# Token rows go to the experts and come back by indirect DMA through HBM, with a reordered routing

**Trace summary.** How to read it: one execution, slowest core, us unless ns; L and a number is a source line. 1 busy time by engine, 2 the same in 40 slices (tenths; PEclk the granted TensorE clock), 3 DMA queues, 4 the chain that set the end, 5 groups by cost and what they waited for, 6 DMA issues and landing times.

```text
span 1953.4 us, 26596 instructions
## 1 busy us (share of the span) xinstructions
PE 1820.1 (93%) x8715; PEld 1505.8 (77%) x8715; DVE 1551.1 (79%) x1920; ACT 1130.3 (58%) x1266; POOL 64.6 (3%) x138
## 2 busy tenths in 40 slices
PE   6897669899998999988999999999999999999996
PEld 6586458778888687786788888888888888888885
DVE  5777875576776776755798988989889899898897
ACT  5232334353443025342777877878778688787775
POOL 4010001000001000011000000000000000000000
PEclk9998889999998999998999999999999999999998
DMA  7364334445655454534798998989989989899893
GB/s 231 118 228 146 134 129 140 130 144 179 221 183 169 139 193 173 185 118 173 285 378 313 376 355 336 369 330 364 378 308 374 365 336 376 307 374 360 334 373 144
DMA packets 187902, 501.36 MB, mean 257 GB/s; under 512 B 8728, under 2 KB 56232, under 8 KB 186552
## 3 DMA queue, kind: packets, MB, share of 16 engines
q1 hardware_dynamic: 183152, 486.57, 68.6%
q0 software_dynamic: 3680, 12.62, 1.9%
q10 hardware_dynamic: 1000, 1.27, 0.3%
HBM read 488.89 MB, written 11.53 MB: 256 GB/s over the span
## 4 chain that ended last, share of the span: by engine, by line
PE 82%; DVE 10%; ACT 2%; issue 2%; DMA 1%; POOL 0%; ACTq 0%; DVEq 0%; POOLq 0%; SPq 0%
PE ps L785 22%; PE ps L787 21%; PE ps L786 21%; PE ps L841 3%; PE ps L821 3%; DVE w_lo L672 2%; DVE arena L552 2%; PE ps L1165 1%; PE ps L788 1%; PE ps L1197 1%; PE ps L789 1%; PE ps L790 1%; PE ps L1107 1%; DMA ring<-in_w_in 1%; ACT w_hi L669 1%
## 5 line engine op out<-in xcount | busy, mean ns | idle before, releaser
L785 PE MATMUL ps<-w_hi,x_hi 128*128 128x512 f32 x1296 | 516.5, 399 | 33.8 <-DVE w_lo L672 21.9
L787 PE MATMUL ps<-w_hi,x_lo 128*128 128x512 f32 x1296 | 508.3, 392 | 0.0
L786 PE MATMUL ps<-w_lo,x_hi 128*128 128x512 f32 x1296 | 508.0, 392 | 0.0
L693 DVE TENSOR_TENSOR w_lo<-ring,w_hi 128x1024 fp32r<-128x1024 f32 x294 | 342.0, 1224 | 7.6 <-DVE a_lo L2188 5.1
L672 DVE TENSOR_TENSOR w_lo<-ring,w_hi 128x2048 fp32r<-128x2048 f32 x97 | 221.7, 2291 | 124.9 <-ACT w_hi L669 121.5
L785 PEld LDWEIGHTS ps<-w_hi,x_hi 128*128 128x128 f32 x1296 | 245.9, 190 | 89.3 <-issue 24.2
L690 ACT ACTIVATE w_hi<-ring 128x1024 fp32r<-128x1024 f32 x288 | 289.0, 1056 | 28.5 <-PE ps L787 28.5
L785 PE MATMUL ps<-w_hi,a_hi 128*128 128x512 f32 x696 | 276.4, 397 | 21.3 <-DVE a_lo L1881 9.4
L669 ACT ACTIVATE w_hi<-ring 128x2048 fp32r<-128x2048 f32 x97 | 185.5, 1915 | 187.9 <-PE ps L787 117.5
L786 PEld LDWEIGHTS ps<-w_lo,x_hi 128*128 128x128 f32 x1296 | 246.1, 190 | 51.4 <-issue 1.7
L787 PEld LDWEIGHTS ps<-w_hi,x_lo 128*128 128x128 f32 x1296 | 245.4, 189 | 52.2
(11 more groups left out here) (294 smaller groups left out, 1958.4 us busy)
## 6 DMA issues: line engine op xcount, KB each, us to landing
ring<-in_moe_w_gate_up SPq DMA_DIRECT2D x107, 1024.0 KB
trigT<-in_moe_w_gate_up SPq DMA_DIRECT2D x64, 1024.0 KB
ring<-in_moe_w_down SPq DMA_DIRECT2D x40, 1024.0 KB
v<-in_moe_w_gate_up SPq DMA_DIRECT2D x32, 1024.0 KB
trigT<-in_moe_w_down SPq DMA_DIRECT2D x32, 1024.0 KB
ring<-in_w_in SPq DMA_DIRECT2D x28, 1024.0 KB
memT<-in_moe_w_gate_up SPq DMA_DIRECT2D x24, 1024.0 KB
memT<-in_moe_w_down SPq DMA_DIRECT2D x24, 1024.0 KB
```

Of the source, the lines that this page charges most:

```text
L693: self.eng.tensor_tensor(lo, src, hi.bitcast(F32), ALU.subtract).then_inc(low_done[self.who], 1)
L785: pe.matmul(o, hi, w_h, start=start, stop=False)
L786: pe.matmul(o, hi, w_l, start=False, stop=False)
L787: return pe.matmul(o, lo, w_h, start=False, stop=stop)
```

**Starting point.**

| what | value |
| --- | --- |
| time, median of 3 | 1958.62 us (1957.79 to 1960.18) |
| profiled execution | 1955.14 us, span 1953.4 us |
| TensorE busy | 1820.1 us (93%) |
| VectorE busy | 1551.1 us (79%) |
| ScalarE busy | 1130.3 us (58%) |
| GpSimd busy | 64.6 us (3%) |
| DMA | 501.36 MB, mean 257 GB/s |
| chain that ended last | TensorE 82%, VectorE 10%, ScalarE 2%, issue 2%, DMA 1% |

**Computes.**

```python
def moe_swiglu(x, router_w, router_b, w_gate_up, w_down):
    ...
    logits = (t @ router_w).astype(jnp.float32) + router_b.astype(jnp.float32)
    top_vals, top_idx = lax.top_k(logits, TOP_K)
    top_w = jax.nn.softmax(top_vals, axis=-1)
    gates = jnp.sum(jax.nn.one_hot(top_idx, N_EXPERTS, dtype=jnp.float32) * top_w[..., None], axis=1)
    out = jnp.zeros((bsz * s, d), jnp.float32)
    for e in range(N_EXPERTS):
        out = out + gates[:, e:e + 1] * swiglu(t, w_gate_up[e], w_down[e]).astype(jnp.float32)
    return out.astype(x.dtype).reshape(bsz, s, d)
```

**Modification.** In HBM there is a new buffer `expert_rows` of 18 blocks of 128 rows. GpSimd clears 17 of them by DMA during the first layer's dense mixer. After the routing each token's row is written by indirect DMA to its two experts' blocks (block e + 1 for expert e). An expert's block is loaded to `xgt` and turned by TensorE into columns; its result goes back to block e. At the end each token gathers its two result rows by indirect DMA, and VectorE adds them to h with the two gate weights. The first expert's columns are still made by the gather matmuls. The routing's small VectorE operations are in another order, the rows' numbers among them behind the first splits; the loop's `gT` and `add` steps are gone; the last block's transpose stands within the down product; the square sums of the final norm wait for each last addition by itself, and the final scaling is one VectorE operation per tile instead of two.

```diff
-    add([("gT",)])
     add([("eT", EJ - 1)])
     down(1)
-    for t in range(TT):
-        for n in range(2):
-            add([("add", t, n)])
...
+BLOCKS = 2 * NE + 2
+ROWS_AT = 14
...
+        rows = nc.dram_tensor("expert_rows", (BLOCKS, P, D), F32, kind="Internal").ap()
+        any_row = rows.rearrange("b p n -> (b p) n")
...
+            def expert_rows(it):
+
+                sp.wait_ge(ga_done, it * 2 + 2)
+                sp.dma_start(xgt, rows[it + 2]).then_inc(xgt_loaded, 16)
+                sp.wait_ge(ye_ready, it * 4 + 1)
+                sp.dma_start(rows[it], ye).then_inc(ye_stored, 16)
+
+            def last_rows(it):
+
+                sp.wait_ge(ye_ready, it * 4 + 1)
+                sp.wait_ge(ye_stored, it * 16)
+                sp.dma_start(rows[it], ye).then_inc(ye_last, 16)
...
+                        if c == ROWS_AT:
+                            expert_rows(e + it0)
...
+            sp.wait_ge(slots_filled, 16 * 2 * TT)
             all_experts(0)
...
                 all_experts(NE)
+                last_rows(2 * NE)
+            with sp.Else():
+                last_rows(NE)
...
+                def columns(i):
+
+                    if i == 0:
+                        pe.wait_ge(xgt_loaded, it * 16 + 16)
+                        pe.wait_ge(ga_read, it * 2 + 2)
+                    for j in range(4):
+                        k = 4 * i + j
+                        ins = pe.transpose(ps[:, 6 + i, j * P:(j + 1) * P], xgt[:, k * P:(k + 1) * P], ident[:, :])
+                    ins.then_inc(ga_done, 1)
+
+                def product_columns(i, o):
+
+                    pe.wait_ge(h1_ready, it * EJ + (h1_0 + i + 1))
+                    for f in range(4):
+                        ins = pe.transpose(o[:, f * P:(f + 1) * P], h1e[:, i % 2, f * P:(f + 1) * P], ident[:, :])
+                    ins.then_inc(mm_done, 1)
...
                         if r == 0:
-                            pe.wait_ge(xg_lo_ready, it * 2 + 2)
+                            pe.wait_ge(xg_lo_ready, it * 2 + 1)
                         os = [lbegin(("gu", r, n)) for n in range(cols // BLK)]
                         per = HALF // cols
                         for c in range(KD // per):
+                            if r == 0 and per * c == KD // 2:
+                                pe.wait_ge(xg_lo_ready, it * 2 + 2)
...
-                            pe.wait_ge(pick_ready, it + 2)
-                            pe.wait_ge(ga_read, it * 2 + 2)
-                            gather(0)
-                    elif name[0] == "eT":
-                        i = name[1]
-                        o = lbegin(name)
-                        pe.wait_ge(h1_ready, it * EJ + (h1_0 + i + 1))
-                        for f in range(4):
-                            ins = pe.transpose(o[:, f * P:(f + 1) * P], h1e[:, i % 2, f * P:(f + 1) * P], ident[:, :])
-                        ins.then_inc(mm_done, 1)
-                    elif name[0] == "gT":
-                        o = lbegin(name)
-                        pe.wait_ge(pickg_ready, it + 1)
-                        for t in range(TT):
-                            ins = pe.transpose(o[:, t * P:(t + 1) * P], pickg[:, t, :], ident[:, :])
-                        ins.then_inc(mm_done, 1)
+                            columns(0)
+                    elif name[0] == "eT" and name != LAST_T:
+                        product_columns(name[1], lbegin(name))
...
+                            if piece == 1 and f == 4:
+                                product_columns(EJ - 1, loop_bank(LAST_T))
                             if f % 4 == 0:
                                 pe.wait_ge(a_lo_ready, it * EJ + (a_0 + (lo // 2 + f // 4 + 1)))
+                            if piece == 1 and f == 8:
+                                columns(1)
...
-                        if piece == 1:
-                            gather(1)
-                    elif name[0] == "add":
-                        _, t, n = name
-                        o = lbegin(name)
-                        if t == 0 and n == 0:
-                            pe.wait_ge(gT_ready, it + 1)
-                            pe.wait_ge(ye_ready, it * 4 + 4)
-                        pe.matmul(o, gT[:, t, :], ye[:, n * BLK:(n + 1) * BLK], start=True, stop=True).then_inc(mm_done, 1)
...
+                    act.wait_ge(slots_cleared, 16 * (BLOCKS - 1))
...
-            act.wait_ge(ga_done, 2)
             for i in range(2):
+                act.wait_ge(ga_done, i + 1)
                 xg_high(i)
...
-            h_sums()
+            for k, (t, n_) in enumerate(((0, 0), (0, 1), (1, 0), (1, 1))):
+                w = slice(n_ * BLK, (n_ + 1) * BLK)
+                act.wait_ge(h_ready, h0 + 1 + k)
+                nc.scalar.activation(hn[:, t, w], h[:, t, w], ACT.Square,
+                                     accum_out=ssq[:, t, n_:n_ + 1]).then_inc(ssq_ready, 1)
...
-            split.first_experts(0, 2)
-            link(V.memset(mask[:, :, :], 0.0))
-            link(V.memset(gate[:, :, :], 0.0))
-            link(V.memset(slot[:, :, :], -1.0))
...
+            split.first_experts(0, 1)
             n = ("pos",)
             o = result(n)
             pos = o[:, 0:TT * NE].rearrange("p (t n) -> p t n", t=TT)
-            steps.by(V.tensor_copy(slot[:, :, 0:NE], pos))
-            steps.by(V.tensor_scalar(slot[:, :, NE:2 * NE], pos, float(P), None, ALU.subtract))
+            link(V.tensor_copy(slot[:, :, :], pos))
+            for t in range(TT):
+                link(V.tensor_scalar(pick[:, t, :], iota, slot[:, t, 0:1], mask[:, t, 0:1], ALU.is_equal, ALU.mult))
+            V.sem_inc(pick_ready, 1)
             link(V.tensor_reduce(tot[:, 0:1], o[:, 2 * NE:3 * NE], AX_X, ALU.max))
...
-            split.first_experts(2, 5)
+            split.first_experts(1, 5)
             for i in range(2):
                 xg_low(i, i + 1)
             split.first_experts(5)
+            note(tope_ready, 1)
+            link(V.tensor_scalar(tw[:, 2, :], tw[:, 1, :], 1.0, None, ALU.add))
+            link(V.reciprocal(tw[:, 2, :], tw[:, 2, :]))
+            link(V.tensor_tensor(tw[:, 3, :], tw[:, 1, :], tw[:, 2, :], ALU.mult))
+            link(V.tensor_tensor(place[:, :, :, :], oneh[:, :, :, :], slot[:, :, :].unsqueeze(1).to_broadcast([P, 2, TT, NE]),
+                                 ALU.mult))
+            link(V.tensor_reduce(rowf[:, 0, :, :], place[:, :, :, :], AX_X, ALU.add))
+            link(V.tensor_scalar(rowf[:, 1, :, :], rowf[:, 0, :, :], float(P), float((NE - 1) * P), ALU.is_ge, ALU.mult))
+            link(V.tensor_tensor(rowf[:, 0, :, :], rowf[:, 0, :, :], rowf[:, 1, :, :], ALU.add))
+            link(V.tensor_scalar(rowf[:, 1, :, :], topi[:, :, 0:2].rearrange("p t i -> p i t"), float(P), float(P),
+                                 ALU.mult, ALU.add))
+            link(V.tensor_tensor(rowf[:, 0, :, :], rowf[:, 0, :, :], rowf[:, 1, :, :], ALU.add))
+            link(V.tensor_copy(row_u[:, :, :], rowf[:, 0, :, :]))
+            V.sem_inc(row_ready, 1)
...
+                    pool.wait_ge(mm_done, AT[("hT3", 0, 3)] + 1)
+                    link(GP.memset(hn[:, 0, :], 0.0))
+                    for k in range(NE):
+                        if k > 0 and k < 6:
+                            pool.wait_ge(mm_done, AT[("fgu", k, 1)] + 1)
+                        for i in range(3 if k == 0 else 2):
+                            pool.dma_start(rows[BLOCKS - 1 - 2 * k - i if i < 2 else 1], hn[:, 0, :]).then_inc(slots_cleared, 16)
...
-                    elif name[0] == "gT":
-                        o = lresult(name)
-                        llink(V.tensor_copy(gT[:, :, :].rearrange("p t n -> p (t n)"), o[:, 0:TT * P]))
-                        V.sem_inc(gT_ready, 1)
-                        lfree(name)
-                    elif name[0] == "add":
-                        _, t, n_ = name
-                        o = lresult(name)
-                        dst = h[:, t, n_ * BLK:(n_ + 1) * BLK]
-                        llink(V.tensor_tensor(dst, dst, o, ALU.add))
+                        dve.wait_ge(ye_ready, it * 4 + (4 + n_))
...
-            for _ in range(2 * TT):
-                V.sem_inc(h_ready, 1)
-
+            for t in range(TT):
+                dve.wait_ge(back_loaded[t], 32)
+                link(V.scalar_tensor_tensor(h[:, t, :], back[:, t, 0, :], tw[:, 2, t:t + 1], h[:, t, :], ALU.mult, ALU.add))
+                for n_ in range(2):
+                    w = slice(n_ * BLK, (n_ + 1) * BLK)
+                    V.scalar_tensor_tensor(h[:, t, w], back[:, t, 1, w], tw[:, 3, t:t + 1], h[:, t, w],
+                                           ALU.mult, ALU.add).then_inc(h_ready, 1)
             for t in range(TT):
                 note(rstd_ready, 1)
-                V.tensor_scalar(hn[:, t, :], h[:, t, :], rstd[:, t:t + 1], None, ALU.mult).then_inc(hn_ready, 1)
-                dve.wait_ge(hn_ready, (3 * L + 1) * TT - TT + t + 1)
```

(122 more changed lines are left out.)

**Effect.** Run time went down by 1.7%.

The changed kernel takes 1923.8 us (median of 4, 1920.97 to 1926.96), against 1958.2 us before: a ratio of 0.983 (95% interval 0.982 to 0.985), 34 us less. The profiled execution has a span of 1925.1 us, against 1953.4 us.

A forecast was written before the change was run, and what follows sets the result against it. TensorE's saving would leave the expert loop bound by loads at 120 us per expert: 1958.6 - 42 (experts) + 11 (held loads) + 3 (tail) = 1930.6, put at 1930 us, range 1914 to 1946.

The forecast's parts named there:

- the loads: Expert loop: once TensorE's work shrinks, weight and row loads bind, 45.1 MB per expert at 376 GB/s, 120 us.
- the start: First expert: fourth and later weight chunks wait for scattered rows, losing four chunks fetched ahead (4.2 MB), 11 us.
- the tail: After the last expert: gather and scatter products (5.6 us) traded for store, indirect gathers and additions; perhaps 3 us longer.
- eight experts at 5.3 us: Expert loop: each expert goes from 125.3 us to the load-bound 120 us, gaining 42 us in all.
- TensorE sets the pace of the expert loop: Expert loop: TensorE, busy almost without a gap, loses about 6.5 us per expert, from 125.3 to 118.8 us.
- The rival of a slower kernel: Expert loop: load holes stay, 351 GB/s, 128.5 us per expert; start and tail add 14 us; 1998 us; slower 0.07.
- 943 us: Ahead of the first expert: estimated moment when rows are scattered and the held weight loads can go on.
- The new routing order: Routing: two early splits leave the path ahead of the router, x_hi overlaps the second gather; little gain if load-bound.

**Why the prediction was right, and where it was not.**

1930 us was predicted, with a range of 1914 to 1946; the kernel took 1923.8 us. One step failed (the loads), one had nearly the right size for the wrong reason (the start), and the tail was sized too small. Part of the closeness is luck: the forecast counted eight experts at 5.3 us (42 us) where the traces show seven periods at 6.95 us (48.6 us). The last expert's gather and scatter products (5.6 us) stood in the eight experts and once more in the tail; seven experts at 5.3 us would have been 37 us.

The main cause of the outcome: one expert takes TensorE 118.39 us instead of 125.34 us, because the gather and spread products by 0/1 and gate matrices are replaced by eight transposes. The seven periods between the first and the last expert give 48.6 us. With products of the old size put back, and nothing else, the period was 125.40 us.

- TensorE sets the pace of the expert loop and loses about 6.5 us per expert. Right: it lost 6.95 us. The forecast's own terms (3.9 and 3.65 us of products and two transposes away, eight transposes of 0.13 us added) come to 6.75 us rather than 6.5. With the products put back the period rose by 7.0 us.
- "The loads then bind", at 376 GB/s and 120 us per expert. This is the step that failed. The row of 10 us that it was taken from (375 GB/s at a share of 0.99) shows what the loads moved while their share stood near 1, not what they could move. The changed kernel moved 45.1 MB in 118.39 us (381 GB/s), 403 to 410 GB/s for 80 us behind the late start, and no engine waited for a load in the steady loop. With three of four transposes left out the period fell to 116.27 us and still no wait ended with a load. The gain per expert was 6.95 us, not 5.3 us. The rival of a slower kernel, in which the rate stays at 351 GB/s, fell with it. The Trainium skill (DMA: Bandwidth & Descriptors, Specifications) gives about 358 GB/s as HBM's limit for one core and 435 GB/s for the fabric. The Trainium skill (HBM Reference, Specifications (TRN2)) adds that a core streaming alone measures well above its share of about 358 GB/s. The 381 to 410 GB/s here lie above 358 and below 435, as the second of these says.
- The loads held back until the rows are scattered cost 11 us. The size was near, the reason was not. It was argued as bytes that a saturated DMA can't fetch later; but behind the hold the loads ran at 403 to 410 GB/s, and TensorE did not wait again. What was lost is a hole of 12.7 us in TensorE's first expert, until the fourth chunk was loaded and split, and behind it ten matmuls at half the clock (0.43 us apart instead of 0.23 us, about 2 us). The moment was forecast well: the loads went on at 949.3 us, 33.3 us behind the last transposes ahead of the router, and 943 us would have been 32.6 us behind them in the kernel before. With the wait moved to just ahead of the first load of an expert's rows, the kernel took 1911.65 us (12.2 us less between the medians), and the stretch from those transposes to the first expert's addition went from 154.7 to 140.2 us; it was 144.6 us before the change. The new routing order, which the forecast valued at next to nothing, and the lighter first expert together therefore bring 4.4 us, which the hold hid: 2.7 us up to the first product and 1.7 us behind it.
- The tail costs 3 us more. It cost 4.6 us: the store of the last result took 3.8 us and the four indirect gathers 7.1 us until VectorE could add, with nothing beside them. The wait of the squares that the change removed gave only part of it back.
- The reordering inside the down product was not in the sum. By itself it is worth 3.0 us per expert in the changed kernel: with the last transpose put back ahead of the second down piece, TensorE stood 1.95 us for VectorE in each expert and was granted a lower clock behind every second of these gaps, and the period was 121.43 us. The gather that was removed had covered this wait; the prediction saw the work that it took off TensorE, not the wait that the work had hidden.
- The clearing of the rows by 17 stores in the first layer costs nothing that can be seen. The changed execution was 5.5 us later at 321 us, before the first of the stores (399.8 us), and 5.7 us later behind all of them. This is read from traces; no kernel with the clearing alone was run.

The sum, as the runs have it: -48.6 (seven periods), +10.0 (first expert with the routing: 14.5 for the held loads, -4.4 for the rest), +4.6 (tail), together -34.0, against -34.4 between the medians.

What stays open: where the ceiling of the loads lies above 388 GB/s as a mean over an expert (410 GB/s over 40 us is the most in the windows shown here), and whether the tail can be had without its two trips through HBM.

**What to carry to other kernels.**

A DMA share near 1 doesn't show a ceiling: look for an engine whose wait ends with a load. Here there was none in the steady loop, and the work taken off the busiest engine was worth its full time, though the loads looked full. When work is removed from a queue, ask which wait it had covered; a transpose moved four chunk halves later kept 3.0 us per expert here. And a wait put ahead of a stream of loads stops the whole stream: put it right ahead of the one transfer that needs it (14.5 us here in the traces, 12.2 us between the medians).

**What was not expected of the hardware.**

- A mean share of 0.99 of the DMA engines, at 380 GB/s, left room: in the same kernel they moved 410 GB/s at a share of 1.03.
- A gap of 1.95 us in an otherwise full TensorE cost more than itself in every second expert: with the last transpose put back, the periods alternated between 122.1 and 120.5 us, and in the longer ones some matmuls behind the gap came 0.43 us apart instead of 0.23 us, the step from 2.4 to 1.2 GHz.
- An indirect DMA of 128 rows of 4 KB kept GpSimd 0.94 to 1.14 us in the changed kernel, with 0.3 us between two, and landed 3.7 us (scatter) and 5.7 us (gather) after its issue in the median.
